# A hybrid decoder layer: the RG-LRU branch run as jobs between the steps of the projection

## The edit

The weight tiles come in another order, so that each xb tile is there early and its gate tile gb soon after. Each RG-LRU block runs in 28 steps of the projection from steps 42, 62, 82 and 102, its gate matmuls as jobs in the job bank. The first tap of the convolution and the square go to ScalarE. The gate is applied by GpSimd from the buffer that the projection left it in; gb is no longer stored to DRAM and read back. To make room there are two raw weight buffers instead of three and one nat buffer instead of two, with the waits that follow. The C cache's batches move from every 8 steps from step 104 to every 6 from step 133, and the splits of the first heads' Q and K to the last two tiles.

```diff
@@
-TILES = [("qa0", 0), ("qa1", 128), ("ka0", 256), ("ka1", 384), ("va0", 512), ("va1", 640),
-         ("vc0", 2560), ("vc1", 2688), ("qc0", 2048), ("qc1", 2176), ("kc0", 2304), ("kc1", 2432),
-         ("xb0", 1024), ("xb1", 1152), ("xb2", 1280), ("xb3", 1408),
-         ("gb0", 1536), ("gb1", 1664), ("gb2", 1792), ("gb3", 1920),
-         ("ga0", 768), ("ga1", 896), ("gc0", 2816), ("gc1", 2944)]
+TILES = [("qa0", 0), ("qa1", 128), ("ka0", 256), ("ka1", 384),
+         ("xb0", 1024), ("qc0", 2048), ("xb1", 1152), ("gb0", 1536), ("qc1", 2176), ("xb2", 1280), ("gb1", 1664),
+         ("xb3", 1408), ("gb2", 1792), ("kc0", 2304), ("kc1", 2432), ("gb3", 1920),
+         ("va0", 512), ("va1", 640), ("vc0", 2560), ("vc1", 2688), ("ga0", 768), ("ga1", 896), ("gc0", 2816), ("gc1", 2944)]
...
-C_STEP = {(13 + b) * KT: b for b in range(NB)}
+C_STEP = {133 + 6 * b: b for b in range(NB)}
+LRU_START = {42 + 20 * f: f for f in range(4)}
+GATE_JOBS = (5, 7, 9, 11)
...
+for _s, _f in LRU_START.items():
+    JOBS.append((_s + 2, "tail", _f, 0))
+    for _i, _k in enumerate(GATE_JOBS):
+        JOBS.append((_s + _k, "gate", _f, _i))
...
-SPLIT_AT = [(NT - 7) * KT + 3, (NT - 6) * KT + 3, (NT - 3) * KT + 3, (NT - 3) * KT + 6]
+SPLIT_AT = [(NT - 2) * KT + 1, (NT - 2) * KT + 4, (NT - 1) * KT + 5, (NT - 1) * KT + 7]
...
-LRU_AT = {1 + 11 * f: f for f in range(4)}
...
-        wraw = [at(f"wraw{i}", [P, KT, P]) for i in range(3)]
+        wraw = [at(f"wraw{i}", [P, KT, P]) for i in range(2)]
+        lru_y = at("lru_y", [P, S])
...
             def load_w(t):
-                if t >= 3:
-                    sp.wait_ge(wl_done, t - 2)
+                if t >= 2:
+                    sp.wait_ge(wl_done, t - 1)
                 c = TILES[t][1]
-                sp.dma_start(wraw[t % 3][:], w_in[:, :, c:c + P]).then_inc(w_landed[t % 3], 16)
+                sp.dma_start(wraw[t % 2][:], w_in[:, :, c:c + P]).then_inc(w_landed[t % 2], 16)
...
-                if kt == 1 and t >= 1 and t - 1 < NT and kind(t - 1) == "gate":
+                if kt == 1 and t >= 1 and t - 1 < NT and NAMES[t - 1] in STORED:
...
+                f = LRU_START.get(step - 20)
+                if f is not None:
+                    pool.wait_ge(lru_rt, f + 1)
+                    pool.wait_ge(lru_xi, f + 1)
+                    pool.tensor_tensor(lru_x[:], lru_x[:], lru_r[:], ALU.mult).then_inc(lru_in, 1)
+                f = LRU_START.get(step - 27)
+                if f is not None:
+                    h, g = tile_of[f"xb{f}"], f"gb{f}"
+                    pool.wait_ge(lru_last, f + 1)
+                    pool.wait_ge(gated, gate_no(TI[g], 2))
+                    pool.tensor_tensor(h[:, 0:S], h[:, 0:S], passing[slot_of(g)][:, 0:S], ALU.mult).then_inc(lru_mix, 1)
...
+                elif k == "gate":
+                    w, k0 = h // 2, (h % 2) * 512
+                    if arg >= 1 and h == 0:
+                        act.wait_ge(lru_in, arg)
+                    if arg >= 1 and h == 2:
+                        act.wait_ge(lru_h, arg)
+                    ins = act.activation((lru_r, lru_x)[w][:, k0:k0 + 512], ps[:, JB, :], ACT.Tanh,
+                                         bias=hb[:, arg, w:w + 1], scale=0.5)
...
+            def lru_events(step):
+
+                f = LRU_START.get(step)
+                if f is not None:
+                    x = tile_of[f"xb{f}"]
+                    act.wait_ge(evac, 3 * (TI[f"xb{f}"] + 1))
+                    act.wait_ge(job_out, JOB_NO["param", 0, 0] + 1)
+                    if f >= 1:
+                        act.wait_ge(lru_om, f)
+                    act.activation(lru_y[:], x[:, 0:S], ACT.Identity, bias=pT[:, f, 4:5], scale=pT[:, f, 3:4])\
+                       .then_inc(conv_first, 1)
...
+                f = LRU_START.get(step - 8)
+                    act.activation(lru_e[:], lru_r[:], ACT.Exp, bias=c4[:, f:f + 1], scale=c4[:, f:f + 1]).then_inc(lru_a, 1)
...
+                f = LRU_START.get(step - 14)
+                    act.activation(lru_y[:], lru_e[:], ACT.Square).then_inc(lru_sq, 1)
+                f = LRU_START.get(step - 18)
+                    act.activation(lru_r[:], lru_r[:], ACT.Sqrt).then_inc(lru_rt, 1)
...
+            def lru_events(step):
+                f = LRU_START.get(step - 1)
+                if f is not None:
+                    x = tile_of[f"xb{f}"]
+                    dve.wait_ge(conv_first, f + 1)
+                    for j in (1, 2):
+                        link(dve.scalar_tensor_tensor(out=lru_y[:, j:S], in0=x[:, 0:S - j], scalar=pT[:, f, 3 - j:4 - j],
+                                                      in1=lru_y[:, j:S], op0=ALU.mult, op1=ALU.add))
...
+                f = LRU_START.get(step - 22)
+                if f is not None:
+                    h = tile_of[f"xb{f}"]
+                    dve.wait_ge(job, JOB_NO["tail", f, 0] + 1)
+                    dve.wait_ge(lru_in, f + 1)
+                    dve.tensor_tensor_scan(h[:, 0:S], lru_e[:], lru_x[:], 0.0, ALU.mult, ALU.add).then_inc(lru_h, 1)
...
+                elif k == "gate":
+                    pe.wait_ge(conv_done, arg + 1)
+                    ins = pe.matmul(ps[:, JB, :], bdiag[:, arg, h // 2, :], lru_y[:, (h % 2) * 512:(h % 2 + 1) * 512],
+                                    start=True, stop=True)
...
-                for i in range(4):
-                    if u - 2 - i in LRU_AT:
-                        f, w, k0 = LRU_AT[u - 2 - i], i // 2, (i % 2) * 512
-                        it = ("gate", f, i)
-                        pe.wait_ge(conv_done, f + 1)
-                        keep_free(pe, it)
-                        pe.matmul(score_bank(it)[:, 0:512], bdiag[:, f, w, :], TMP[0][:, k0:k0 + 512],
-                                  start=True, stop=True).then_inc(scored, 1)
```

More of the change, by code:

```diff
@@ L61 @@
 GATES = [n for n in NAMES if n[0] == "g"]
-GATE_AT = {n: i for i, n in enumerate(GATES)}
+STORED = ["ga0", "ga1", "gc0", "gc1"]
+GATE_AT = {n: i for i, n in enumerate(STORED)}
+US_ORDER = ["qa0", "qa1", "ka0", "ka1", "va0", "va1", "vc0", "vc1", "qc0", "qc1", "kc0", "kc1",
+            "xb0", "xb1", "xb2", "xb3", "gb0", "gb1", "gb2", "gb3", "ga0", "ga1", "gc0", "gc1"]
+UI = {n: i for i, n in enumerate(US_ORDER)}
+ROWS = {0: ("qa0", "qa1", "ka0", "ka1"), 1: ("va0", "va1", "vc0", "vc1"), 2: ("qc0", "qc1", "kc0", "kc1"),
+        3: ("xb0", "xb1", "xb2", "xb3")}
 MIX = ["qa0", "qa1", "xb0", "xb1", "xb2", "xb3", "qc0", "qc1"]
@@ L91 @@
 PICK_AT = {v_step(NCH * b + NCH - 1) + 4: b for b in range(NB)}
-C_STEP = {(13 + b) * KT: b for b in range(NB)}
-JOBS = [(8 * 1 + 2, "param", 0, 0), (8 * 1 + 5, "state", 0, 0),
-        (8 * 4 + 1, "rows", 0, 0), (8 * 8 + 1, "rows", 1, 0), (8 * 12 + 1, "rows", 2, 0),
-        (8 * 16 + 1, "rows", 3, 0), (8 * 16 + 3, "tail", 0, 0)]
+C_STEP = {133 + 6 * b: b for b in range(NB)}
+LRU_START = {42 + 20 * f: f for f in range(4)}
+assert all(s >= KT * (TI[f"xb{f}"] + 1) and s + 27 > KT * (TI[f"gb{f}"] + 1) for s, f in LRU_START.items())
+GATE_JOBS = (5, 7, 9, 11)
+JOBS = [(8 * 1 + 2, "param", 0, 0), (8 * 1 + 5, "state", 0, 0)]
+for _r, _ns in ROWS.items():
+    JOBS.append((8 * (max(TI[_n] for _n in _ns) + 1) + 1, "rows", _r, 0))
 for _n in ("ka0", "ka1", "va0", "va1", "vc0", "vc1", "kc0", "kc1"):
     for _h in range(2):
-        JOBS.append((8 * (TI[_n] + 1) + 3 + 3 * _h, "turn", _n, _h))
+        JOBS.append((8 * (TI[_n] + 1) + 3 + 4 * _h, "turn", _n, _h))
+for _s, _f in LRU_START.items():
+    JOBS.append((_s + 2, "tail", _f, 0))
+    for _i, _k in enumerate(GATE_JOBS):
+        JOBS.append((_s + _k, "gate", _f, _i))
 for _s, _b in C_STEP.items():
     JOBS.append((_s + 13, "cpv", _b, 0))
-SPLIT_AT = [(NT - 7) * KT + 3, (NT - 6) * KT + 3, (NT - 3) * KT + 3, (NT - 3) * KT + 6]
+SPLIT_AT = [(NT - 2) * KT + 1, (NT - 2) * KT + 4, (NT - 1) * KT + 5, (NT - 1) * KT + 7]
 JOBS.sort()
@@ L127 @@
         ITEMS += [("s", _u + 1, c) for c in range(2 if UNITS[_u + 1][0] < HA else 1)]
-    for _i in range(4):
-        if _u - 2 - _i in LRU_AT:
-            ITEMS += [("gate", LRU_AT[_u - 2 - _i], _i)]
     if _u - 2 in NORM_AT:
@@ L206, in build @@
         top[0] -= 4 * 2 * DL
+        c_base = top[0]
         kc = at("kc", [P, 3, W_BR])
@@ L209, in build @@
         s_end = top[0]
+        top[0] = c_base
+        lru_x, lru_e = at("lru_x", [P, S]), at("lru_e", [P, S])
+        assert top[0] <= s_end
         top[0] = s_base
@@ L230, in build @@
         nat_base = top[0]
-        nat = [at(f"nat{i}", [P, NQ, P]) for i in range(2)]
+        nat = at("nat", [P, NQ, P])
+        lru_r = at("lru_r", [P, S])
         p_end = top[0]
@@ L302, in build @@
         MB, JB, RB, VB = 4, 5, 6, 7
[L305 removed]
+        gate_d = dram("gate_d", [len(STORED), P, SW])
         q_d = dram("q_d", [2, NB, W_BR])
@@ L327, in build @@
         x_in = [sem(f"x_in{i}") for i in range(3)]
-        w_landed = [sem(f"w_in{i}") for i in range(3)]
+        w_landed = [sem(f"w_in{i}") for i in range(2)]
```

(88 more changed lines are left out.)

136 lines of the change are left out of this document (35 added, 101 removed).

## What the kernel has to compute

```python
qa, ka, va, ga, xb, gb, qc, kc, vc, gc = split(rms_norm(x, ln_pre) @ w_in)      # (tokens, 3072)
a_core = diff_attn(qa, ka, va, lam)
xcv = conv4_causal(xb, conv_w) + conv_b                                        # (tokens, 512)
r = sigmoid(block_diag(xcv, w_rgate) + b_rgate)                                # 8 blocks of 64
i = sigmoid(block_diag(xcv, w_igate) + b_igate)
log_a = -8.0 * r * softplus(-lru_lambda); a = exp(log_a)
bterm = sqrt(-expm1(2 * log_a)) * (i * xcv)
h[t] = a[t] * h[t - 1] + bterm[t]                                              # scan over the tokens
c_core = dilated_attn(qc, kc, vc)
y = concat(rms_norm(a_core) * silu(ga), h * silu(gb), c_core * silu(gc)) @ w_out
out = x + rms_norm(y, ln_post)
```

## The kernel as it stood

| what | value |
| --- | --- |
| median of 3 runs | 834.15 us (834.08 to 837.23) |
| span of the profiled execution | 831.0 us (its own time is not listed apart) |
| busy: TensorE, VectorE, ScalarE, GpSimd | 746.6 (90%), 527.7 (64%), 335.3 (40%), 283.4 us (34%) |
| projection steps, first and last start of their matmuls | 45.2 and 411.7 us |
| RG-LRU, VectorE passes per block | 808, 1284, 1277, 1282, 1220, 1222 ns and the scan's 2284 ns |
| RG-LRU, ScalarE passes per block | 4 x 687, 1230, 1240 and 1057 ns |
| RG-LRU, GpSimd passes per block | 1893, 2367 and 2372 ns |
| DMA | 123.31 MB, mean 148 GB/s |

### Its profile

How to read it: one execution, slowest core, us unless ns; L and a number is a source line. 1 busy time by engine, 2 the same in 40 slices (tenths; PEclk the granted TensorE clock), 3 DMA queues, 4 the chain that set the end, 5 groups by cost and what they waited for, 6 DMA issues and landing times.

```text
span 831.0 us, 11879 instructions
## 1 busy us (share of the span) xinstructions
PE 746.6 (90%) x4432; PEld 603.0 (73%) x4432; DVE 527.7 (64%) x845; ACT 335.3 (40%) x729; POOL 283.4 (34%) x195
## 2 busy tenths in 40 slices
PE   4799979999988998899899998988697699989996
PEld 4699979888867887788756675666565566678884
DVE  5565675465638677577678857978847865862222
ACT  6522223231312222132147746667267655661011
POOL 4123434647445455456314224401405620000000
PEclk9999989999999999999959769798696789999999
DMA  7542667896777689685842522002102501813221
GB/s 223 210 142 79 207 178 225 259 314 205 254 250 260 238 298 315 231 270 177 288 127 77 88 63 81 25 1 77 51 1 76 146 8 31 48 40 115 102 102 51
DMA packets 80243, 123.31 MB, mean 148 GB/s; under 512 B 13751, under 2 KB 57063, under 8 KB 80186
## 3 DMA queue, kind: packets, MB, share of 16 engines
q0 software_dynamic: 18432, 67.12, 24.6%
q1 hardware_dynamic: 61754, 55.43, 23.2%
HBM read 109.79 MB, written 12.77 MB: 147 GB/s over the span
## 4 chain that ended last, share of the span: by engine, by line
PE 64%; DVE 13%; DMA 9%; issue 5%; ACT 5%; POOL 2%; SPq 1%; ACTq 0%; DVEq 0%; POOLq 0%
PE ps L1774 8%; PE ps L1835 7%; PE ps L1776 7%; PE ps L1775 7%; DMA kbuf<-in_cache_a_k,index 5%; PE ps L1819 4%; PE ps L1907 4%; PE ps L1802 3%; PE ps L1908 3%; PE ps L1909 3%; PE ps L1749 3%; PE ps L1804 3%; DMA qrep_c<-q_d 3%; PE ps L1803 2%; PE ps L1852 2%
## 5 line engine op out<-in xcount | busy, mean ns | idle before, releaser
L1774 PE MATMUL ps<-xh,wh 128*128 128x344 f32 x576 | 196.3, 341 | 1.5 <-DVE xl L1185 1.5
L1775 PE MATMUL ps<-xl,wh 128*128 128x344 f32 x576 | 186.6, 324 | 0.0
L1776 PE MATMUL ps<-xh,wl 128*128 128x344 f32 x576 | 186.5, 324 | 0.0
L1242 DVE TENSOR_TENSOR prod<-kbuf,qrep 128x1024 f32<-128x1024 f32 x64 | 89.6, 1400 | 79.6 <-DMA kbuf<-in_cache_a_k,index 79.1
L1774 PEld LDWEIGHTS ps<-xh,wh 128*128 128x128 f32 x576 | 110.6, 192 | 23.5 <-issue 23.0
L727 POOL DMA_INDIRECT kbuf<-in_cache_a_k,index x64 | 73.0, 1140 | 121.6 <-DVE sc L1244 115.1
L1775 PEld LDWEIGHTS ps<-xl,wh 128*128 128x128 f32 x576 | 111.0, 193 | 0.0
L1776 PEld LDWEIGHTS ps<-xh,wl 128*128 128x128 f32 x576 | 110.5, 192 | 0.0
L735 POOL DMA_INDIRECT vbuf<-in_cache_a_v,index x64 | 67.2, 1050 | 92.4 <-PE ps L1749 78.4
L720 POOL TENSOR_TENSOR wl<-wraw,wh 128x1024 fp32r<-128x1024 f32 x24 | 60.7, 2529 | 74.2 <-ACT wh L844 74.1
L1004 ACT ACTIVATE E<-T,negmax 128x128 f32<-128x128 f32 (+7 forms) x96 | 73.6, 769 | 25.8 <-DVE negmax L1383 25.7
(11 more groups left out here) (262 smaller groups left out, 1276.0 us busy)
## 6 DMA issues: line engine op xcount, KB each, us to landing
wraw<-in_w_in SPq DMA_DIRECT2D x24, 512.0 KB, 8.0
gate_d<-passing SPq DMA_DIRECT2D x8, 516.0 KB, 5.0
TMP<-gate_d SPq DMA_DIRECT2D x8, 516.0 KB, 4.1
xraw<-in_x_prompt SPq DMA_DIRECT2D x8, 512.0 KB, 5.8
out<-nat SPq DMA_DIRECT2D x8, 512.0 KB, 5.5
kc<-in_w_out SPq DMA_DIRECT2D x8, 512.0 KB, 3.5
x_res<-in_x_prompt SPq DMA_DIRECT2D x8, 512.0 KB, 4.0
out<-y_sb SPq DMA_DIRECT2D x8, 512.0 KB, 2.9
```

The lines of the kernel that those rows point to most:

```text
L1242: link(dve.tensor_tensor(prod[:], kbuf[n % 2][:], qrep[b % 2][:].unsqueeze(1).to_broadcast([P, CH, W_BR]), ALU.mult))
L1774: pe.matmul(pr, wh[t % 2][:, k, :], xh[:, k, cols], start=(k == 0), stop=False)
L1775: pe.matmul(pr, wh[t % 2][:, k, :], xl[:, k, cols], start=False, stop=False)
L1776: ins = pe.matmul(pr, wl[t % 2][:, k, :], xh[:, k, cols], start=False, stop=(k == KT - 1))
```

## Expected

TensorE was taken to set the projection's pace (busy 95.59 of 100 us, clock 0.98), less so the early attention. Terms -16 -18 -8 in the attention and +17 +11 in the projection, about -14 us, gave 820 us, range 805 to 838.

## Timing with the edit

Change in run time: +1.7%.

The changed kernel takes 852.36 us (median of 4 runs, 845.41 to 858.61) where the kernel before takes 835.69 us in the runs beside it: a ratio of 1.0172 with a 95% interval of [1.0107, 1.0238]. It is slower, clear of the noise, though whether by 2% or less is not settled. Run again on another occasion it took 848.80 us beside 831.79 us.

What follows compares the result with a forecast made beforehand.

Steps and rivals of the forecast that it cites:

- -42 us in the attention: Attention: gate matmuls, the rest of the RG-LRU chain and clock were to save 16, 18 and 8 us.
- +28 us in the projection: Projection: moved gate matmuls were to add 17 us and stalls 11 us.
- 16 us of gate matmuls: Attention: gate matmuls leave its chain, where they held 6.4% from 425 to 680 us, 16.3 us.
- 18 us of vector and scalar passes: Attention: convolution, products, scan, tanh and exp passes with table loads leave the chain, counted as 15 to 20 us.
- 8 us of clock: Attention: fewer stops bring back some granted clock, 8 us, estimated from levels 0.76 and 0.81 against 1.00.
- The matmuls' move: Projection: the gate matmuls, 19.0 us of TensorE, are not saved but enter here, adding 15 to 19 us.
- the vector and scalar passes would fit under the projection's matmuls: Projection: VectorE is busy only 58.04 of 100 us, so most of the moved passes fit under the matmuls.
- The projection's stalls: Projection: fuller VectorE and ScalarE, C cache packed at six steps a batch, late Q and K splits; 10 to 12 us.
- strongest rival: Projection: packed C-cache chain and inserted jobs delay bank releases, growing it 50 us to 842 us; slower overall given 0.15.

## Review

### Why the prediction was wrong

The forecast was 820 us, by -42 us in the attention and +28 us in the projection. The measured changes are -33.1 us in the stretch after the projection and +50.8 us in the projection, and the kernel ended at 852.36 us.

**The attention: right in kind, 9 us too much.** The forecast counted 16 us of gate matmuls, 18 us of vector and scalar passes and 8 us of clock. The stretch after the projection fell from 419.1 to 386.0 us (382.4 us in a second profiled run), near the 34 us of the first two terms, and the gate matmuls are gone from its chain. The mis-sized term is the clock: it was to rise once the branch's stops were gone, and the granted clock is 0.86 before and 0.85 after. What sets it stays open: with the passes cut to 16 columns, or left out, this stretch got shorter though it holds none of the branch (386.0, 382.4 and 383.8 us at full width, 375.4 and 379.4 us with narrow passes, 368.3 us without them, where the clock was 0.90).

**The matmuls' move: right.** That the gate matmuls would be paid again in the projection holds: on the chain a pair of records is 0.86 us at full clock, 13.8 us for 16 matmuls (an estimate), a little under the 15 to 19 us put on it. That the vector and scalar passes would fit under the projection's matmuls holds too as far as the projection shows: cutting all passes to 16 columns took 12.8 us off TensorE's busy time there, which is about the gate matmuls, and nothing off the time that it stood still (42.7 and 44.0 us). By the medians the width was worth 17.6 us in the old place (831.99 to 814.35 us) and 19.7 us in the new one (848.80 to 829.12 us).

**The projection's stalls: this is the step that failed.** The forecast put 10 to 12 us on stalls, and put them on fuller VectorE and ScalarE, on C's batches every six steps and on the late splits. Less the 13.8 us of gate matmuls, the projection grew by 37 us. The last two causes, tried together in the kernel before, cost nothing: 832.75 us, ratio 1.0006. What the diff showed and the forecast did not price are the things that had to make way: one of three weight buffers, one of two buffers for turned K and V, the early load of C's first keys, and the order of the weight tiles. The 50.8 us, taken apart by one profiled execution of each kernel into time in which TensorE was busy and time in which it stood still (length less busy time):

| step | projection us | busy | standing still |
| --- | --- | --- | --- |
| C packed and late splits, in the old kernel | 368.4 - 366.7 = 1.7 | +3.1 | -1.4 |
| new order of the tiles with its turns (branch left out, buffers kept) | 383.2 - 368.4 = 14.8 | +2.4 | +12.4 |
| the branch's jobs and waits, with passes of 16 columns | 388.9 - 383.2 = 5.7 | +8.4 | -2.7 |
| the buffers given up and the late keys | 406.0 - 388.9 = 17.1 | -1.1 | +18.3 |
| the passes at full width | 417.5 - 406.0 = 11.5 | +12.8 | -1.3 |

**The main cause** of the slowdown is therefore not the work that moved but the room and the order that its move took: some 32 us of the 50.8 us, and all of the 25.2 us that TensorE stood still longer (17.5 to 42.7 us), against the 33 us that the rest of the kernel gave back. The buffers' share is the surest, since the times show it too: with narrow passes, giving the buffers and the early keys back took the kernel from 829.12 to 816.54 us, and storing the one buffer of turned tiles in two halves took the changed kernel from 848.80 to 839.02 us. Which of the buffers or the keys weighs how much was not tried. The order's share is argued more than shown: it compares kernels that differ in the branch as well, and no run changed the order alone. Single executions carry several us of their own: the kernel before with narrow passes, whose projection nothing was done to, took 374.6 us for it where 366.7 us were taken before, and the same changed kernel took 417.5 and 419.7 us. Measured against the 374.6 us, the order's share is 8.6 us, so it is to be read as some 9 to 15 us, and how the order makes the sample caches' gathers late stays open.

**A number that came out by luck.** The forecast named as its strongest rival that the packed C batches and the inserted jobs would delay the release of banks, and that the projection would grow by 50 us. It grew by 50.8 us, but not by that path: packing C alone changed the projection by 1.7 us, and the one stop at a bank was 4.2 us.

**What a stop costs.** All transfers but the gathers leave through one queue, and TensorE takes its work in order as well. In the changed kernel C's first query was issued 11 us long and landed after 16 us; VectorE's product waited for it, TensorE's turn of the maximum for VectorE, and the projection's matmuls stood 4.8 us behind that turn. The kernel before has this stop too, with 4.0 us, so it shows how a late transfer reaches TensorE and is not what the change added. After a stop comes a second price. Two pieces of the chain of waits of the changed kernel, first after the stop at C's first maximum and then 5 us later (start, us, what):

```profile
330.31 0.29 PE ps L1794
...
335.48 0.16 PE ps L1794
```

The same matmul takes 0.29 us at half clock (the granted clock is 0.50 from 329.0 to 333.7 us) and 0.16 us at full clock. Sixteen matmuls in a row ran at the slower level there, about 2 us more on top of the stop of 4.8 us (an estimate from the two durations). Over the whole projection the mean granted clock went from 0.98 to 0.94. Its growth of 50.8 us is 25.2 us of standing still and 25.6 us of busy time, 349.2 to 374.8 us; of these 13.8 us are the gate matmuls, and the 11.8 us left are for the most part the lower clock, which is again an estimate.

The Trainium skill, page "TensorE: Matmul & The Clock Gate", section "Terms", gives the penalty of throttled time as that time multiplied by one minus the clock's ratio. This trace agrees: between 1.2 and 2.4 GHz the ratio is a half, and the two durations of one matmul, 0.29 and 0.16 us, stand nearly in it.

### What to carry to other kernels

When work is moved into a stage that is already full, price what has to make way for it (buffers halved, loads that now wait for a scratch area, an order of tiles turned round) before the work itself. Here the work's width cost about the same at either place (17.6 and 19.7 us), and what made way for it cost more. A buffer that is only written out by DMA can often be released in halves, which here gave back about 10 us for no memory. In a stage where TensorE runs at full clock, count a stop twice: once for its length, and once for the slower matmuls behind it (4.8 us and about 2 us at the one stop looked at). And before a stop is called the cause of a slowdown, look for it in the kernel before: the most striking one here stood there too.

### What the runs showed of the hardware

Issuing one and the same kind of transfer, C's query of 128 KB, took 10.97 us at 309.08 us of the changed kernel's trace and 0.43 us at 330.00, as the queue's rows above show. The issues from 298.71 to 320.05 us followed one another without a gap, so what stood last in the row started 10 us after the first. Such rows are not peculiar to the changed kernel: in the kernel before the issue of one weight tile took 6.16 us, and in the kernel with the new order, all buffers and no branch that of C's first query took 8.53 us. Nor does a short issue mean a short transfer: in the kernel before C's first query was issued in 0.57 us and was waited for during 14.12 us. The windows around the row of issues (columns as above):

```profile
310.00:321.00 11.00, 6.46 (x29) 5.61 (x30) 4.89 (x4) 0.22 (x1) 1.96 (x3) 0.69 0.92 233
...
332.00:343.00 11.00, 11.00 (x75) 9.40 (x74) 8.48 (x15) 2.33 (x7) 4.39 (x5) 0.91 0.95 320
```

With a DMA share of 0.92 the engines moved 233 GB/s from 310 to 321 us, and 320 GB/s at 0.95 from 332 to 343 us: the busy share did not tell the rate.
